# Expert routing with shorter searches, gates fetched back in three places, and an earlier gelu

**Trace summary.** The page is one execution under the profiler, slowest core; times in us unless marked ns, Lnnn a source line. Parts: engine busy times, 40 slices in busy tenths (PEclk is TensorE's granted clock), DMA queues, the critical chain, the costliest instruction groups (busy, mean ns, idle before and its releaser), DMA issues.

```text
span 3504.9 us, 33203 instructions
## 1 busy us (share of the span) xinstructions
PE 2960.4 (84%) x11580; PEld 2008.8 (57%) x11580; DVE 2194.5 (63%) x4190; ACT 563.0 (16%) x1341; POOL 1274.5 (36%) x1028
## 2 busy tenths in 40 slices
PE   8898889886697986899569988899956998888992
PEld 6447657765545654564255557578855465555641
DVE  0214889958965765355641325888699977664667
ACT  0101111116800000000022331111077000000000
POOL 0000311344364665345500000312644455565564
PEclk9999999998898998999889979999978999899996
DMA  8224568998699999889912105556976999999997
GB/s 327 72 74 166 210 231 301 371 394 295 184 401 360 411 403 379 309 344 410 411 37 72 36 25 198 216 201 240 413 255 211 338 387 406 406 365 365 384 409 295
DMA packets 261060, 991.36 MB, mean 283 GB/s; under 512 B 24752, under 2 KB 57904, under 8 KB 227376
## 3 DMA queue, kind: packets, MB, share of 16 engines
q0 software_dynamic: 147456, 536.94, 40.4%
q1 hardware_dynamic: 109856, 438.33, 33.0%
q10 hardware_dynamic: 3600, 14.18, 1.1%
HBM read 970.32 MB, written 19.04 MB: 282 GB/s over the span
## 4 chain that ended last, share of the span: by engine, by line
PE 46%; DMA 24%; DVE 15%; ACT 7%; POOL 4%; issue 3%; SPq 1%; DVEq 0%; ACTq 0%; POOLq 0%
PE psum L716 14%; PE psum L704 9%; DMA big<-in_v,idx 9%; PE psum L539 6%; DMA big<-in_u,idx 5%; PE psum L505 5%; DMA wring<-in_d 4%; POOL big L1680 4%; ACT rows L949 3%; PE psum L613 2%; DMA rows<-in_d 2%; DVE big L1396 2%; PE psum L743 2%; DMA wring<-in_wstream 2%; PE psum L586 2%
## 5 line engine op out<-in xcount | busy, mean ns | idle before, releaser
L1680 POOL DMA_INDIRECT big<-in_u,idx x512 | 640.3, 1251 | 1594.3 <-DVE idx L1317 780.1
L1680 POOL DMA_INDIRECT big<-in_v,idx x512 | 634.0, 1238 | 602.7 <-DVE hs L1406 472.7
L1406 DVE SCALAR_TENSOR_TENSOR hs<-big,dots,hs 128x1024 f32<-128x1024 f32 x512 | 648.4, 1284 | 231.3 <-DMA big<-in_v,idx 230.1
L1396 DVE CUSTOM_DVE_ANT_0 big<-big,hs 128x1024 f32<-128x1024 f32 x512 | 616.6, 1224 | 199.8 <-DMA big<-in_u,idx 193.7
L704 PE MATMUL psum<-hT,wring 128*128 128x256 f32 x2752 | 629.1, 389 | 93.1 <-DMA wring<-in_d 92.9
L704 PEld LDWEIGHTS psum<-hT,wring 128*128 128x128 f32 x2752 | 535.1, 195 | 199.0 <-issue 118.5
L716 PE MATMUL psum<-wring,big 128*128 128x512 f32 x1360 | 601.6, 598 | 23.0 <-DMA wring<-in_v 19.9
L716 PEld LDWEIGHTS psum<-wring,big 128*128 128x128 f32 x1360 | 260.7, 192 | 334.7 <-issue 309.2
L704 PE MATMUL psum<-hT,rows 128*128 128x256 f32 x1344 | 305.3, 386 | 47.6 <-DMA rows<-in_d 47.6
L922 ACT ACTIVATE big<-psum 128x512 f32<-128x512 f32 x128 | 76.4, 597 | 1614.5 <-PE psum L704 1614.5
L704 PEld LDWEIGHTS psum<-hT,rows 128*128 128x128 f32 x1344 | 259.5, 194 | 98.0 <-issue 60.4
(11 more groups left out here) (184 smaller groups left out, 2462.7 us busy)
## 6 DMA issues: line engine op xcount, KB each, us to landing
wring<-in_wstream SPq DMA_DIRECT2D x105, 1024.0 KB, 4.9
wring<-in_d SPq DMA_DIRECT2D x86, 1024.0 KB, 8.1
wring<-in_v SPq DMA_DIRECT2D x85, 1024.0 KB, 9.3
rows<-in_v SPq DMA_DIRECT2D x43, 1024.0 KB, 9.4
rows<-in_d SPq DMA_DIRECT2D x42, 1024.0 KB, 8.0
big<-spread SPq DMA_DIRECT2D x16, 1024.0 KB, 26.6
rows<-in_wstream SPq DMA_DIRECT2D x11, 1024.0 KB, 7.3
big<-in_wfirst SPq DMA_DIRECT2D x8, 1024.0 KB, 22.3
```

The source lines that it names most:

```text
L1396: dve.tensor_tensor_reduce(buf, buf, hs[:, t, :], 1.0, 0.0, ALU.mult, ALU.add, dots[:, t, s:s + 1]).then_inc(g_used, 1)
L1406: dve.scalar_tensor_tensor(total, ring[:, q % RING, :], dots[:, t, s:s + 1], total, ALU.mult, ALU.add).then_inc(g_used, 1)
L1680: pool.indirect_dma_start(ring[:, q % RING, :], None, table, bass.IndirectOffsetOnAxis(ap=idx[:, t, s:s + 1], axis=0)).then_inc(g_got[q % ...
```

**Starting point.**

| what | value |
|---|---|
| time, median of 3 | 3507.13 us |
| time of the profiled execution, and its span | 3506.72 us, 3504.9 us |
| busy PE, VectorE, ScalarE, GpSimd | 84%, 63%, 16%, 36% of the span |
| DMA | 991.36 MB, mean 283 GB/s |
| expert gathers | 1024 (512 of u, 512 of v); VectorE takes 1.22 us per dot, 1.28 us per add |
| gates fetched back (`big<-spread`) | 16 x 1024 KB, median 26.6 us from issue to landing |
| VectorE idle before L1413 (gates times gelu) | 70.0 us in 2 places, until the gelu of L970 |

**Task.**

```python
def peer(h, w_q, sub_keys, u, v):
    q = (ht @ w_q).reshape(t, PEER_HEADS, 2, PEER_HALF)                    # 8 heads, 2 halves of 128
    sub_scores = jnp.einsum('thpd,hpkd->thpk', q, sub_keys)                # 16 lists of 128 per token
    s_top, i_top = lax.top_k(sub_scores, PEER_TOPK)                        # best 16 of each list, sorted
    cand_s = (s_top[:, :, 0, :, None] + s_top[:, :, 1, None, :])           # 16 x 16 sums per head
    cand_i = (i_top[:, :, 0, :, None] * PEER_N_KEYS + i_top[:, :, 1, None, :])
    best_s, best_pos = lax.top_k(cand_s.reshape(...), PEER_TOPK)           # best 16 of the sums
    expert_idx = jnp.take_along_axis(cand_i, best_pos, axis=-1)
    gates = jax.nn.softmax(best_s, axis=-1)
    # per token, over its 8 * 16 experts:
    act = jax.nn.gelu(jnp.einsum('td,ted->te', xb, u[ib]))
    out = jnp.einsum('te,ted->td', gb * act, v[ib])
```

**Modification.** Three things change. First, a head's 16 x 16 sums are searched in 112 places instead of 256: all 16 partners for the first four of the one list, the first four partners for the other twelve; the rank pair is then decoded from the place with a few more small operations. For tiles 1 to 3 the searches read the scores where they are, and write values and places where they are used, without copies before and after. Second, the first three fetches of gates, which stood together before entry 14 of `LATER`, stand before entries 14, 19 and 26. Third, tile 1's gelu stands after chunk 23 instead of 26 in layer 0, and after chunk 26 instead of 27 in layer 1.

```diff
+FULL_A, FEW_B = 4, 4
+CANDS = FULL_A * TOPK + (TOPK - FULL_A) * FEW_B
+SHIFTED = FULL_A * TOPK // FEW_B - FULL_A
-GELU1_AT = (26, 27)
+GELU1_AT = (23, 26)
+FETCH_AT = (14, 19, 26)
...
-                    if i == A_FREE + DSLOTS - 1:
-                        for b in range(G_BUFS):
-                            fetch_gates(L, b)
+                    if i in FETCH_AT:
+                        fetch_gates(L, FETCH_AT.index(i))
...
             def route_lists(L, t, i, g):
-                me(dve.tensor_copy(stage, sc1[:, g * i:g * i + g, :] if t == 1 else sc[:, t, bass.ds(g * i, g), :]))
-                top16([stage[:, l, :] for l in range(g)], tv4, ti4)
+                if t:
+                    lists = slice(g * i, g * i + g)
+                    from_scores = sc1[:, lists, :] if t == 1 else sc[:, t, lists, :]
+                    top16([from_scores[:, l, :] for l in range(g)], [stage[:, l, :] for l in range(g)],
+                          tv[:, lists, :], r.places[:, lists, :])
+                    if lists.stop == LISTS:
+                        me(dve.tensor_copy(tif, r.places))
+                    me.sync()
+                    return
+                me(dve.tensor_copy(stage, sc[:, t, bass.ds(g * i, g), :]))
+                stages = [stage[:, l, :] for l in range(g)]
+                top16(stages, stages, tv4, ti4)
...
             def route_heads(L, t, i, g):
-                me(dve.tensor_tensor(cand, by_head[:, hh, 0, :].unsqueeze(3).to_broadcast(full),
-                                     by_head[:, hh, 1, :].unsqueeze(2).to_broadcast(full), ALU.add))
-                top16([r.candf[:, l, :] for l in range(g)], bv4, bp4.rearrange("p (l k) -> p l k", l=g))
-                me(dve.tensor_copy(bs[:, PLACE[t], hh, :], bv4))
+                for cand, rows_a, cols_b in ((r.cand_few, slice(0, FULL_A), slice(0, TOPK)),
+                                             (r.cand_more, slice(FULL_A, TOPK), slice(0, FEW_B))):
+                    part = [P, g, rows_a.stop - rows_a.start, cols_b.stop]
+                    me(dve.tensor_tensor(cand, by_head[:, hh, 0, rows_a].unsqueeze(3).to_broadcast(part),
+                                         by_head[:, hh, 1, cols_b].unsqueeze(2).to_broadcast(part), ALU.add))
+                sums = [r.candf[:, l, :] for l in range(g)]
+                top16(sums, sums, bs[:, PLACE[t], g * i:g * i + g, :] if t else bv4,
+                      bp4.rearrange("p (l k) -> p l k", l=g))
+                if t == 0:
+                    me(dve.tensor_copy(bs[:, PLACE[t], hh, :], bv4))
+                me(dve.tensor_scalar(more_a, bp4, 2, None, ALU.logical_shift_right))
                 me(dve.tensor_scalar(ra4, bp4, 4, None, ALU.logical_shift_right))
-                me(dve.tensor_scalar(rb4, bp4, TOPK - 1, None, ALU.bitwise_and))
+                me(dve.tensor_scalar(more_b, bp4, float(FULL_A * TOPK), float(TOPK - FEW_B), ALU.is_lt, ALU.mult))
+                me(dve.scalar_tensor_tensor(ra4, ra4, float(SHIFTED), more_a, ALU.add, ALU.max))
+                me(dve.tensor_scalar(more_b, more_b, float(FEW_B - 1), None, ALU.add))
+                me(dve.tensor_tensor(rb4, bp4, more_b, ALU.bitwise_and))
...
-            def top16(lists, best, where):
+            def top16(lists, rests, best, where):
...
-                            me(dve.match_replace(values, best[:, l, w], values, LOWEST))
+                            me(dve.match_replace(rests[l], best[:, l, w], values, LOWEST))
```

More of the change, by code:

```diff
@@ L193, in bass_trunk @@
         iota = kc[:, K_IOTA:K_IOTA + TOPK]
+        iota_shifted = kc[:, K_IOTA + SHIFTED:K_IOTA + SHIFTED + TOPK]
         iota_keys = kc[:, K_IOTA:K_IOTA + NK]
@@ L265, in cut @@
                     return mem[:, a:b].rearrange("p (l k) -> p l k", **dims) if dims else mem[:, a:b]
-                self.cand = mem[:, 0:n].rearrange("p (h a b) -> p h a b", h=g, a=TOPK)
-                self.candf = cut(0, n, l=g)
+                best = cut(0, n, l=g)
+                self.candf = best[:, :, 0:CANDS]
+                self.cand_few = best[:, :, 0:FULL_A * TOPK].rearrange("p h (a b) -> p h a b", a=FULL_A)
+                self.cand_more = best[:, :, FULL_A * TOPK:CANDS].rearrange("p h (a b) -> p h a b", b=FEW_B)
                 self.pick1, self.pick2 = cut(n, 2 * n, k=TOPK), cut(0, n, k=TOPK)
@@ L274, in __init__ @@
                 self.ra4, self.rb4 = cut(at + 4 * k, at + 5 * k).bitcast(U32), cut(at + 5 * k, at + 6 * k).bitcast(U32)
+                self.places = cut(2 * n + 768, 2 * n + 1024, l=LISTS).bitcast(U32) if g == 2 else None
                 self.e1, self.e2 = cut(at + 6 * k, at + 7 * k), cut(at + 7 * k, at + 8 * k)
@@ L1271, in head_steps @@
             def head_steps(g):
-                return 5 * g + 11
+                return 5 * g + 16
             def route_lists(L, t, i, g):
@@ L1289, in route_heads @@
                 full = [P, g, TOPK, TOPK]
-                cand, pick1, pick2, bv4 = r.cand, r.pick1, r.pick2, r.bv4
+                pick1, pick2, bv4 = r.pick1, r.pick2, r.bv4
+                more_a, more_b = r.e1.bitcast(U32), r.e2.bitcast(U32)
                 bp4, ra4, rb4 = r.bp4, r.ra4, r.rb4
@@ L1304, in route_heads @@
-                for pick, rank in ((pick1, ra4), (pick2, rb4)):
-                    me.sync(0 if pick is pick1 else 1)
-                    me(dve.tensor_tensor(pick, iota.unsqueeze(1).to_broadcast([P, n, TOPK]),
+                for cand, rows_a, cols_b in ((r.cand_few, slice(0, FULL_A), slice(0, TOPK)),
[3 more added lines that the diff above has]
+                                         by_head[:, hh, 1, cols_b].unsqueeze(2).to_broadcast(part), ALU.add))
@@ new lines, in route_heads @@
+                me.sync(1)
+                me(dve.scalar_tensor_tensor(ra4, ra4, float(SHIFTED), more_a, ALU.add, ALU.max))
+                me.sync(1)
+                me(dve.tensor_scalar(more_b, more_b, float(FEW_B - 1), None, ALU.add))
+                me.sync()
+                me(dve.tensor_tensor(rb4, bp4, more_b, ALU.bitwise_and))
+                for pick, rank, steps in ((pick1, ra4, iota_shifted), (pick2, rb4, iota)):
+                    me.sync(1)
+                    me(dve.tensor_tensor(pick, steps.unsqueeze(1).to_broadcast([P, n, TOPK]),
@@ L1375, in top16 @@
                     settle()
-                    for l, values in enumerate(lists):
+                    for l, values in enumerate((lists, rests)[r]):
                         me(dve.max(best[:, l, w], values))
                     settle()
-                    for l, values in enumerate(lists):
+                    for l, values in enumerate((lists, rests)[r]):
                         me(dve.max_index(where[:, l, w], best[:, l, w], values))
```

**Predicted.** Limits in turn per layer: VectorE during the searches, the DMA from the gate products on, with one hole before the gelu. 20 + 15 + 20 + 5 = 60 us, rounded down to 55, gave 3452 us, range 3420 to 3488.

**After the run.** Change in run time: -0.32%.

The changed kernel takes 3490.60 us (median of 12 runs), beside 3505.88 us for the kernel before on the same chips: a ratio of 0.9968, 95% interval 0.9958 to 0.9978. It is 0.3% faster where 1.6% was forecast. The profiled execution took 3487.2 us, its span is 3485.4 us.

A forecast was written before the change was run, and what follows sets the result against it.

The forecast's parts named there:

- the searches: Candidate searches over 112 places and list pieces without copies: 20 us kept in layer 0 and 15 us in layer 1.
- The fetches, counted as zero: First three gate fetches, spread over the stream of chunks: they move the same bytes, so zero gain was counted.
- strongest way to slower: Separate fetches each stop the stream 26.6 us; two more stops per layer, half the gains: near 3580 us; slower overall 0.06.
- VectorE to set the pace: Layer 0 while the searches run, 406 to 609 us: VectorE is the limit, busy 175 of 203 us, DMA at 0.75.
- The gelu: Tile 1's gelu, three chunks sooner in layer 0, one in layer 1: 20 us and 5 us saved.
- the DMA's idle share: Layer 0, 1447 to 1508 us: of some 54 us less gelu waiting, only 0.35 of 61 us, 20 us, returns.

**Why the prediction was wrong.**

The change is 0.3% faster, not 1.6%, because it holds two gains and a loss. The earlier gelu alone takes the kernel to 0.9926 of before (some 26 us), the shorter searches alone to 0.9966 (12 us), and the spread fetches alone to 1.0042 (15 us lost). Gelu and searches without the spread give 0.9906 (33 us); with it 0.9968, so on top of the others the spread costs 0.6%, about 22 us. The main cause of the small gain is the spread of the fetches: with it taken back the changed kernel needs 3472.87 us, inside the range forecast (3420 to 3488). Against the forecast itself nearly as much is missing at the searches, 23 us of 35.

- **The fetches, counted as zero, were the step that failed.** The prediction said that spreading them moves the same bytes. It does, but on the same queue as the stream of weight chunks, and a fetch arrives in 512-byte pieces that take turns, one for one, with the gathers' pieces: 28 ns against 149 ns on average. So 1 MB takes 22 to 23 us beside running gathers and 3.8 us without, and chunks behind it wait. Three together run beside gathers for only a part of their time: VectorE soon waits for the first of them, frees no gather buffer, and the other two go through while the gathers rest. On its own, the third runs beside gathers from start to end.

  TensorE stood 19.5 us in layer 0 and 7.4 us in layer 1 for the three together; spread, it stood 11.0 and 14.7 us in layer 0 and 15.1 us in layer 1. With the spread alone it waited 42.6 us for chunks of v instead of 27.3, 15 us more, as much as that kernel lost. The stage from the dense sums to the end grows by 7 us in layer 0 (795.0 to 802.5 us, or 773.6 to 780.4 with gelu and searches changed) and by 9 to 11 us in layer 1 (778.9 to 787.5, or 778.3 to 789.3).

  The prediction named this mechanism as its strongest way to slower, but priced it at 26.6 us for each of two more stops per layer, where TensorE, with two landed chunks left to work on, stood 11 to 15 us at a stop. Of the 22 us lost on top of gelu and searches, 14 are TensorE's longer waits for chunks of v; the rest was not traced. In layer 1 the stage ends in every run with VectorE's adds, 22 us or more behind the last dense sum, so there the loss reaches the end by way of VectorE; a run that let VectorE weigh the chunks later did not bring it back (3493.54 us), and through which of its waits it comes was not settled.
- **The searches were mis-sized in their effect: 35 us forecast, 12 measured.** The operations cost what was estimated (269 ns for 418; a two-head piece 8.1 us instead of 9.5), and VectorE came to layer 0's gate products 27 us sooner. But 20 of the 35 us were to come there, and there the dense stream on TensorE was the limit: before, it ended at 818 us, VectorE at 823. After, VectorE waited 25.7 us for it. The prediction took VectorE to set the pace, busy 175 of 203 us; the same row has TensorE busy 192 us, and when TensorE's stream ends was not asked. Layer 1 gave 10 us: before, TensorE had waited 13.1 us there for VectorE. That the freed time was real is shown by a run with the new searches and ten more expert rows worked on in the wait: 0.9923 of before, against 0.9966 without them, and the same start of the dense sums.
- **The gelu was right in sum, in part by luck: 25 us forecast, 26 measured.** By the stages, 21 us came from layer 0 (795.0 to 773.7 us), where 20 were forecast; layer 1, for which 5 us were kept, gave none (778.9 to 779.2), and 4 us lie ahead of the dense sums, where the two kernels do not differ. That only some 20 of 52 us of waiting come back was argued from the DMA's idle share, 0.35 of 61 us, and so it came out. The trace adds how: while VectorE stood at the gelu, the gathers rested, and the last fetch took 3.8 us; with the gelu sooner it runs beside the gathers and takes 22 us. The waits moved to the weighing of chunks, from 145.9 to 204.6 us with the gelu alone, and TensorE's last dense sum from 1715 to 1733 us, where VectorE's adds, which had ended at 1758 us, now end too.

**What to carry to other kernels.**

Before counting a gain on one engine, look up when the second engine reaches the same meeting point: a chain of waits names only the last, and 5 us of slack turn a saving of 27 us into a wait. A transfer of small pieces is priced by what runs beside it, not by its bytes; put such transfers where the large-piece traffic rests, and several of them at once if they must stop the stream anyway. Price a stop of a buffered stream by what the engine behind it stands, not by the transfer: of 28.4 us TensorE stood 14.7. Time an item that is placed "after chunk n" by when chunk n comes: whatever stops the stream moves it too.

**What the runs showed of the hardware that was not expected.**

The same 1 MB from DRAM in 2048 pieces of 512 bytes took 3.8 us with 13 gather pieces beside it and 22 to 23 us with some 2050. The gather pieces, rows of 4 KB at 166 ns and about one in nine of 4 bytes at 9 ns, held an engine for 149 ns on average; the number of pieces, not of bytes, shared the engines between the two queues. During such stretches the fetch moved at 44 to 47 GB/s, and the gathers at 316 to 340 GB/s.
